# Recurrent heads of a hybrid block: scans that restart behind each chunk's middle, decays and logarithms in PSUM, and a new order of the work

## The chip, the cores and the metric

The program runs on all 8 cores of one Trainium2 chip, one batch element on each core, with no traffic between cores. The metric is the device time in microseconds (us) of the slowest core, from a program's start to its end. Every core has five instruction streams, each in its own order: TensorE (PE; its weight loads are shown as PEld), VectorE (DVE), ScalarE (ACT), GpSimd (POOL) and SyncE (SP), which here only issues DMAs. They wait for one another through semaphores.

## What is computed

Two layers over 2048 latent tokens of width 1024 and 256 context tokens. The even layer has four differential softmax attention heads beside four bidirectional recurrent (HGRN2) heads; the odd layer has gated spatial mixing beside a short convolution. The change lies in the recurrent heads. Of the reference, cut down:

```python
def hgrn_gates(f_raw, lb):
    f = lb + (1.0 - lb) * jax.nn.sigmoid(f_raw)
    return 1.0 - f, jnp.log(f)                       # k, log_f

def step(S, inp):                                    # chunks of 64 tokens
    qb, kb, vb, gb = inp
    G = jnp.cumsum(gb, axis=2)
    decay = jnp.exp(jnp.where(mask, G[t] - G[s], -jnp.inf))
    A = jnp.einsum('bhtk,bhsk,bhtsk->bhts', qb, kb, decay)
    o = A @ vb + (qb * jnp.exp(G)) @ S
    S_new = jnp.exp(G_last) * S + (kb * jnp.exp(G_last - G)).T @ vb

o = scan(q, k_f, v, g_f) + flip(scan(flip(q), flip(k_b), flip(v), flip(g_b)))
y = rms_norm(o, hgrn_g) * silu(gate)                 # then y @ w_out, residual
```

## The kernel before

The even layer's projections for attention come first (45 to 195 us of the trace), then attention (to 478 us), then the recurrent heads (478 to 836 us), then output projection, residual and the odd layer's gated part ("tail"), then the convolution part.

**Work of the recurrent heads.** Keys and states lie with the 128 key channels on the partitions and tokens along the columns. A head's 2304 tokens are one context block of 256 and four blocks of 512. A *pair* is one block in the forward direction (d=0) and one in the backward direction (d=1): pair p of a head takes blocks p and (5-p) mod 5, so there are 5 pairs a head and 20 in all, numbered a = 5h+p; the pairs with p=0 have half the columns. A pair passes through these pieces, named as in the code:

- `f`: TensorE projects the two forget inputs (2 x 8 matmuls, L769). ScalarE turns them into the gate with Exp, Ln, Exp (L892, L896, L900), and later into log f (`lf`, Ln, L907).
- `scan`: VectorE sums the logs inside each chunk of 64 (L1051, L1053).
- `mid`: VectorE takes the sums at each chunk's middle and edges with seven small operations (L981 to L992), GpSimd subtracts the middle from the whole block (L1094).
- `E`: ScalarE makes the state's factors (L918), q's decay exp(+) (L924) and k's decay exp(-) (L925); GpSimd multiplies k by its decay (`kg`, L1102), VectorE multiplies q by its decay (`qg`, L1033).
- `T`: TensorE transposes kg (L786), ScalarE copies it out (L881). `A`: TensorE forms the scores of the chunks (L796), VectorE masks and copies them (L1001).
- `U0`, `U1`: TensorE forms the states' updates of four chunks for each direction (L816), VectorE carries the states on, one operation a chunk and direction (L1020), GpSimd scales them for the outputs (`Smid`, L1120). Every wait of the U matmuls on S0 and S1 is a wait for L1020 of the group before.
- `O`: for a finished block TensorE adds scores times values and states times q (L829, L835) and ScalarE squares it (L941). `SS`: TensorE sums the squares over channels (L855), ScalarE takes Ln and Exp (L947, L949); `fin`: VectorE and GpSimd normalize and gate (L1058, L1108).
- Once only: `v` (18 tiles of values, L749, copied by ScalarE, L868), `gate` (16 blocks through Silu, L758, L872), `q` (four blocks a head, L777, copied by ScalarE, L932), `ada` (16 small products for the next layer's modulation, L843; its weights are loaded by GpSimd's queue, L129), `mods`, and `wo` (eight output weights times the gate, VectorE, L1062).

**What sets the order.** Nothing is scheduled by a tool. `hgrn_order` walks over steps s = 0, 1, ...; in step s each engine issues the pieces of its own row of the table `HGRN_STEP`, in that row's order (the rows of before are the removed lines of the diff below), and `step_events` says which pair a piece handles in this step. Before: `f`, `lf`, `scan` handle pair s; `mid`, `E`, `qg` handle pair s-1; `T`, `A`, `U` handle pair s-2. `outputs_of` puts a head's four outputs, two at a time, into two consecutive steps. `HgrnUses` gives each piece its PSUM bank: a piece that writes a bank waits until the piece before it in that bank was read. Ahead of step 0 stand 13 value tiles and 4 gates, and inside `f` of pair 0 `stage_end` makes all engines wait for one another. At the end, SyncE first loads the output weights (`sp_wo0`), each behind the `wo` that frees its place, and then the first rows of x (`sp_tail`).

## Time and profile before

| what | value |
|---|---|
| median of 3 runs | 1193.18 us (1192.44 to 1195.61) |
| profiled execution, first to last instruction | 1192.8 us on its slowest core (1186.7 to 1192.8 over the cores) |
| granted TensorE clock, mean of the cores | 0.934 to 0.940 |
| busy over the span | PE 84%, DVE 58%, ACT 57%, POOL 42% |
| chain that ended last | PE 63%, DVE 14%, "issue" 9%, DMA 5%, ACT 5%, POOL 3% |

The page gives the profiled execution no time of its own beside the span of its instructions; 1192.8 us is 0.4 us under the median, so sums made on the trace carry over to the median with 0.4 us added. Each core's trace is read by engine: an engine that is busy for nine tenths of a stretch bounds it, and where none is, the order in which the engines wait for one another does. Shares over the whole span mix the stages and say nothing on the recurrent heads.

### The profile page before, as it was taken

To read this page: it belongs to the slowest core of one execution; us is meant where nothing else is said; L and a number is where in the kernel's file an instruction comes from. 1 tells how busy PE (TensorE), PEld (TensorE's weight loads), DVE (VectorE), ACT (ScalarE), POOL (GpSimd) and SP (SyncE) were. 2 spreads that over 40 slices of the span, in tenths; PEclk is the share of its full clock that TensorE was granted. 3 is DMA by queue.
4 is the path that set the end of the run, shared out by engine and by line. 5 is a ranking of instruction groups with operands and counts; after the bars stand their busy time and mean duration, and the time that the engine had idled before them with its cause. 6 is when DMAs were issued, how large, how long until landed. Compare 5 with 4: busy or idle time off the path is not lost.

```text
span 1192.8 us, 21809 instructions; the slowest of 8 cores (1186.7 to 1192.8 us)
## 1 busy us (share of the span) xinstructions
PE 1004.8 (84%) x7453; PEld 529.0 (44%) x7453; DVE 688.1 (58%) x1500; ACT 684.5 (57%) x985; POOL 504.4 (42%) x475
## 2 busy tenths in 40 slices
PE   1589999999999999998785765734799997899998
PEld 0244554555565556444343343422344443344443
DVE  3359896244334433225979989896476664255343
ACT  1056666999999999368777585852234443222200
POOL 2279995111111111124857766685345453123100
PEclk9899999999999999998798796966799998899999
DMA  9971210400000000244241411157933324420168
GB/s 206 156 161 54 72 36 1 72 2 1 2 16 2 2 2 2 54 54 54 37 63 19 63 19 19 20 109 169 236 102 106 110 90 106 71 71 19 71 212 281
DMA packets 44797, 87.64 MB, mean 73 GB/s; under 512 B 4848, under 2 KB 29584, under 8 KB 43536
## 3 DMA queue, kind: packets, MB, share of 16 engines
q0 software_dynamic: 26544, 29.36, 17.0%
q1 hardware_dynamic: 18144, 56.89, 15.3%
q8 instruction: 60, 0.98, 0.3%
q14 instruction: 49, 0.40, 0.1%
HBM read 98.81 MB, written 16.79 MB: 97 GB/s over the span
## 4 chain that ended last, share of the span: by engine, by line
PE 63%; DVE 14%; issue 9%; DMA 5%; ACT 5%; POOL 3%; DVEq 1%; another core or an unknown queue 0%; ACTq 0%; POOLq 0%; SPq 0%
PE psum L477 13%; PE psum L1414 9%; PE psum L441 8%; PE psum L1249 6%; PE psum L1423 5%; DMA arena<-ada_w 3%; PE psum L777 3%; PE psum L749 2%; PE psum L285 2%; PE psum L288 2%; PE psum L758 2%; DVE arena L1020 2%; DMA arena<-x 2%; PE psum L299 2%; PE psum L293 2%
## 5 line engine op out<-in xcount | busy, mean ns | idle before, releaser
L492 ACT ACTIVATE arena<-psum 128x1024 bf16<-128x1024 f32 x288 | 266.2, 1108 | 7.9 <-PE psum L477 7.9
L477 PE MATMUL psum<-arena 128*128 128x129 bf16 x2304 | 184.1, 222 | 8.2 <-DVE arena L510 6.0
L477 PEld LDWEIGHTS psum<-arena 128*128 128x128 bf16 x2304 | 131.7, 98 | 77.0 <-issue 62.0
L441 PE MATMUL psum<-arena 64*128 64x512 bf16 x576 | 112.5, 388 | 2.0 <-DVE arena L364 1.2
L1414 PE MATMUL psum<-arena 128*128 128x512 bf16 x512 | 112.9, 384 | 0.0
L548 POOL TENSOR_TENSOR arena<-arena 128x4 f32<-128x4 f32 x16 | 16.1, 1008 | 218.4 <-DVE arena L532 218.4
L1120 POOL TENSOR_TENSOR arena<-arena 128x512 bf16<-128x512 f32 x64 | 87.4, 1385 | 29.4 <-DVE arena L1020 29.4
L1249 PE MATMUL psum<-arena 128*128 128x512 bf16 x384 | 87.9, 386 | 0.0
L1414 PEld LDWEIGHTS psum<-arena 128*128 128x128 bf16 x512 | 50.6, 99 | 61.8 <-issue 2.8
L1020 DVE SCALAR_TENSOR_TENSOR arena<-arena,psum 128x128 f32<-128x128 f32 x272 | 73.3, 339 | 7.9 <-PE psum L816 4.5
L816 PE MATMUL psum<-arena 64*128 64x128 bf16 x288 | 18.0, 256 | 69.2 <-DVE arena L1020 59.0
L769 PE MATMUL psum<-arena 128*128 128x512 bf16 (+1 forms) x320 | 72.6, 386 | 1.4 <-ACTq L109 1.4
L1222 PE MATMUL psum<-arena 128*128 128x512 bf16 x256 | 61.4, 396 | 4.8 <-POOL arena L1108 4.8
L1509 POOL TENSOR_TENSOR arena<-arena 128x512 bf16<-128x512 f32 x16 | 26.1, 1629 | 92.8 <-DVE arena L1481 92.8
L390 POOL TENSOR_TENSOR arena<-arena 128x1024 bf16<-128x1024 f32 x18 | 42.4, 2356 | 39.3 <-DVE arena L340 39.1
L1102 POOL TENSOR_TENSOR arena<-arena 128x512 bf16<-128x512 f32 (+1 forms) x40 | 48.2, 1218 | 25.4 <-ACT arena L925 16.9
L510 DVE COPY arena<-psum 128x390 f32<-128x390 f32 (+1 forms) x48 | 21.9, 512 | 63.2 <-PE psum L477 63.2
L538 DVE COPY arena<-psum 128x512 bf16<-128x512 bf16 x16 | 6.8, 425 | 89.1 <-PE psum L452 89.1
L1249 PEld LDWEIGHTS psum<-arena 128*128 128x128 bf16 x384 | 37.6, 99 | 43.3 <-issue 3.1
L1283 ACT ACTIVATE arena<-arena 128x1024 bf16<-128x1024 f32 x16 | 16.9, 1058 | 68.0 <-DVE arena L1321 68.0
L1423 PE MATMUL psum<-arena 128*128 128x512 bf16 x256 | 55.4, 379 | 0.0
L402 POOL TENSOR_TENSOR arena<-arena 128x16 f32<-128x16 f32 (+1 forms) x18 | 50.0, 2775 | 12.6 <-DVE arena L357 12.6
(189 smaller groups left out, 1987.7 us busy)
## 6 DMA issues: line engine op xcount, KB each, us to landing
arena<-x SPq DMA_DIRECT2D x32, 512.0 KB, 4.6
out<-arena SPq DMA_DIRECT2D x32, 512.0 KB, 5.2
arena<-ada_w POOLq DMA_DIRECT2D x16, 512.0 KB, 5.8
arena<-out SPq DMA_DIRECT2D x16, 512.0 KB, 5.7
arena<-ada_w POOLq DMA_DIRECT2D x4, 1024.0 KB, 31.7
arena<-even_w_A POOLq DMA_DIRECT2D x4, 1024.0 KB, 57.6
arena<-even_w_out SPq DMA_DIRECT2D x8, 512.0 KB, 6.5
arena<-odd_w_D POOLq DMA_DIRECT2D x4, 1024.0 KB, 13.2
```

The source lines that it names most:

```text
L402: pool.tensor_tensor(out=k.qrs[t % 2][:, lo:16], in0=k.qss[t % 2][:, lo:16], in1=k.mh[:, lo:16], op=ALU.pow).then_inc(s["qrs"], 1)
L441: mm = pe.matmul(k.bank(3 + 2 * (g % 2) + m), lhsT=k.qkT[rows, 4 + b // 4, j * 128:(j + 1) * 128], rhs=k.qkT[rows, b // 4, q0:q0 + 512], s ...
L477: mm = pe.matmul(acc_of(k, m, t)[:, 0:129], lhsT=k.Et[g % 3][:, m * 512 + t * 128:m * 512 + (t + 1) * 128], rhs=k.vaug[:, j, b // 4, 0:129 ...
L492: e = act.activation(out=k.Et[g % 3], in_=k.psum[:, 3 + 2 * (g % 2):5 + 2 * (g % 2), :].rearrange("p b n -> p (b n)"), func=AF.Exp)
L769: mm = pe.matmul(k.bank(u.bank)[:, 0:nt], lhsT=k.wB[h % 2][:, 1 + d, c, :], rhs=k.hT[:, c, t0:t0 + nt], start=(c == 0), stop=(c == 7))
L1020: dve.scalar_tensor_tensor(out=k.Vin[d][:, cn % 8, :], in0=k.Vin[d][:, c % 8, :], scalar=k.m[d][:, c:c + 1], in1=pu, op0=ALU.mult, op1=ALU ...
L1102: pool.tensor_tensor(out=k.kg[d][:, 0:nt], in0=k.sig[par][d][:, 0:nt], in1=k.lf[par][d][:, 1:1 + nt], op=ALU.mult).then_inc(s["kg"], 1)
L1120: pool.tensor_tensor(out=k.Smid[d][:, c0 - 4:c0, :], in0=k.Vin[d][:, c0 % 8:c0 % 8 + 4, :], in1=k.m[d][:, c0:c0 + 4].unsqueeze(2).to_broad ...
L1222: mm = pe.matmul(k.bank(u.bank), lhsT=k.yT[:, c, t * 128:(t + 1) * 128], rhs=k.o_wo[c][:, n * 512:(n + 1) * 512], start=(c == 0), stop=(c ...
L1249: mm = pe.matmul(k.bank(u.bank), lhsT=k.h1[:, c, i * 128:(i + 1) * 128], rhs=k.wC[:, g, c, :], start=(c == 0), stop=(c == 7))
L1414: mm = pe.matmul(k.bank(u.bank), lhsT=k.wD[j][:, g, c, :], rhs=k.h1[:, c, b * 512:(b + 1) * 512], start=(c == 0), stop=(c == 7))
L1423: mm = pe.matmul(k.bank(u.bank), lhsT=k.yT[:, c, i * 128:(i + 1) * 128], rhs=k.o_wo[c][:, n * 512:(n + 1) * 512], start=(c == 0), stop=(c ...
```

## The change

- `smask`, which restarts the sum, is zero at column 32 of each chunk instead of column 0, and both directions' scans run forward from the last value of the block before. What stands in the buffer `Hb` at a chunk's middle is then the exponent of the state's factor itself; the seven small operations of `mid` go, and one Exp (`M`, with one more of a single column, "joint") takes their place on ScalarE.
- GpSimd subtracts the middle from one half of each chunk only (`sub`).
- log f is written into the PSUM bank of `f` (so `f` of the next pair waits for the scan, semaphore G), and the scan reads it there. q's decay is written into the banks 2 and 3, which `A` uses too, so it waits for VectorE's copy of the `A` before; `qg` reads it there.
- All 16 gates stand ahead of step 0; 18 value tiles in steps 0 to 3 (5, 5, 4, 4), copied by VectorE; in steps 2 and 3 they all go through bank 7.
- `T` and `A` move one step forward, to pair s-1. One output a step instead of two, and a last head with two twice. In steps 3 and 4 of a head (s mod 5) the output stands first on TensorE.
- `q`, `T`, `ada`, `SS` share one bank, the one of 6 and 7 that the current output leaves free. `ada` moves to steps 4 to 17, and ScalarE copies it.
- `stage_end` goes; constants and head weights are loaded or made during attention. At the end `sp_joint` loads three output weights, x, the modulation rows and constants, and then the other output weights; `wo` moves two steps forward. The arena is laid out anew for this.

The core of the diff:

```diff
-V_ORDER = (0, 1, 2, 3, 4, 5, 14, 15, 16, 17, 6, 7, 12, 13, 8, 9, 10, 11)
-V_FIRST = 13
-V_STEP = (0, 0, 1, 2, 2)
-GATES_FIRST = 4
-GATE_STEP = (0, 1, 2, 2, 3, 3, 4, 4, 5, 5, 6, 6)
+V_ORDER = (0, 1, 2, 3, 16, 17, 4, 5, 14, 15, 6, 7, 12, 13, 8, 9, 10, 11)
+V_STEP = (0, 0, 0, 0, 0, 1, 1, 1, 1, 1, 2, 2, 2, 2, 3, 3, 3, 3)
+Q_STEP = ((1, 4), (2,), (3,), (), ())
 
 HGRN_STEP = {
-    "pe": (("v", 0), ("gate", 0), ("f", 0), ("T", 0), ("ada", 0), ("U0", 0), ("q", 0), ("A", 0), ("mods", 0), ("O", 0), ("U1", 0), ("SS", 0)),
-    "act": (("v", 0), ("gate", 0), ("T", 0), ("f", 0), ("E", 0), ("mods", 0), ("O", 0), ("q", 0), ("lf", 0), ("SS", 0)),
-    "dve": (("mid", 0), ("ada", 0), ("U0", 0), ("A", 0), ("qg", 0), ("scan", 0), ("U1", 0), ("fin", 0)),
-    "pool": (("mid", 0), ("ada", 0), ("E", 0), ("U0", 0), ("U1", 0), ("fin", 0)),
+    "pe": ("O_early", "U0", "f", "U1", "v", "O_late", "q0", "T", "A", "q1", "ada", "mods", "SS"),
+    "act": ("M", "SS_prev", "E0", "f0", "E1", "f1", "ln", "lf", "O", "q0", "T", "q1", "ada", "mods"),
+    "dve": ("mods", "U0", "A_prev", "qg", "fin_prev", "U1", "v", "scan", "wo"),
+    "pool": ("load", "sub", "kg", "U0", "fin_prev", "U1", "ada"),
 }
 
 
 def outputs_of(s):
...
+    h, r = divmod(s - 6, 5)
+    if 0 <= h < 3 and r < 4:
+        return [(h, (2, 1, 4, 3)[r])]
+    if h == 3 and r < 2:
+        return [(3, b) for b in ((2, 3), (1, 4))[r]]
...
+    a1, a2 = s - 1, s - 2
+    if name in ("f", "f0", "f1", "ln", "lf", "scan"):
+        if 0 <= s < N_PAIRS:
+            yield name, s, 0
+    elif name in ("q0", "q1"):
+        if 0 <= s < N_PAIRS:
+            blocks = Q_STEP[s % 5]
+            if len(blocks) > int(name[1]):
+                yield "q", s // 5, blocks[int(name[1])]
...
+    elif name in ("M", "E0", "E1", "sub", "kg", "qg", "T", "A"):
+        if 0 <= a1 < N_PAIRS and (name not in ("qg", "A") or a1 % 5):
+            yield name, a1, 0
+    elif name == "A_prev":
+        if 0 <= a2 < N_PAIRS and a2 % 5:
+            yield "A", a2, 0
...
+    elif name == "wo":
+        for c in range(8):
+            if s == N_PAIRS + c // 3:
+                yield "wo", c, 0
+    elif name in ("O_early", "O_late"):
+        if (name == "O_early") == (s % 5 >= 3):
+            for h, b in outputs_of(s):
+                yield "O", h, b
+    else:
+        for h, b in outputs_of(s - 1 if name.endswith("_prev") else s):
+            yield name.replace("_prev", ""), h, b
...
+    def free_bank(self):
+
+        return 6 if self.n_out == 0 else 6 + (self.n_out - 1) % 2
...
+        elif what == "v":
+            n = self.n_v
+            self.n_v += 1
+            self.of[what, a, i] = bk.take((7, 2, 3)[n % 3] if V_STEP[n] < 2 else 7)
         elif what == "T":
...
+            self.of["T", a] = bk.take(self.free_bank())
         elif what == "A":
-            self.of["A", a, 0] = bk.take(3)
-            self.of["A", a, 1] = bk.take(7)
+            for d in range(2):
+                self.of["A", a, d] = bk.take(2 + d)
         elif what == "f":
-            self.of["f", a, 0] = bk.take(0)
-            self.of["f", a, 1] = bk.take(1)
-        elif what == "q":
-            self.of["q", a, 0] = bk.take(0)
-            self.of["q", a, 1] = bk.take(1)
-        elif what == "ada":
-            self.of["ada", a] = bk.take(6 + a % 2)
-        elif what == "mods":
-            self.of["mods", a] = bk.take(2)
+            for d in range(2):
+                self.of["f", a, d] = bk.take(d, 0)
+        elif what in ("q", "ada", "mods"):
+            self.of[what, a, i] = bk.take(self.free_bank())
         elif what == "O":
-            self.of["O", a, i] = bk.take((6, 7)[self.n_out % 2])
+            self.of["O", a, i] = bk.take(7 - self.n_out % 2)
             self.of["n", a, i] = self.n_out
             self.n_out += 1
         elif what == "SS":
-            self.of["SS", a, i] = bk.take((2, 3)[self.of["n", a, i] % 2])
+            self.of["SS", a, i] = bk.take(self.free_bank() if a < 3 else self.of["n", a, i] % 2)
...
+def act_decays(k, of, a, d):
+    act, w, s = k.act, k.w["act"], k.s
+    h, p, par = a // 5, a % 5, a % 2
+    nt = 512 if p else 256
+    sa = 1.0 if d == 0 else -1.0
+    H = k.Hb[par][:, d, 1 - d:1 - d + nt]
+    w.wait_ge(s["sub"], 2 * a + d + 1)
+    w.wait_ge(s["kg"], 2 * (a - 1) + d + 1)
+    act.activation(out=k.Em[d][:, 0:nt], in_=H, func=AF.Exp, scale=-sa, bias=k.lbv[:, 3, d, h:h + 1]).then_inc(s["Em"], 1)
+    if p:
+        u = of["A", a, d]
+        w.wait_ge(s["free%d" % u.bank], u.before)
+        act.activation(out=k.bank(u.bank), in_=H, func=AF.Exp, scale=sa).then_inc(s["Ep"], 1)
...
+        elif what == "M":
+            nch = nt // 64
+            if a >= 4:
+                h4, g4 = (a - 4) // 5, pair_groups((a - 4) % 5)[-1]
+                for d in range(2):
+                    w.wait_ge(s["S%d" % d], 35 * h4 + min(35, 4 * (g4 + 1)))
+                    w.wait_ge(s["Smid%d" % d], 8 * h4 + g4)
+            w.wait_ge(s["G"], 2 * (a + 1))
+            mids = k.Hb[par][:, :, 1:513].rearrange("p d (c l) -> p d c l", l=64)[:, :, 0:nch, 31:32]
+            act.activation(out=k.mt[a % 4][:, 0:16].rearrange("p (d c) -> p d c", d=2)[:, :, 0:nch].unsqueeze(3), in_=mids, func=AF.Exp).then_inc(s["mid"], 1)
+            if p:
+                w.wait_ge(s["sub"], 2 * a)
+                w.wait_ge(s["mid"], a + 1)
+                act.activation(out=k.mt[a % 4][:, 16:17], in_=k.Hb[1 - par][:, 1, 0:1], func=AF.Exp, scale=-1.0, bias=k.Hb[par][:, 1, 512:513]).then_inc(s["joint"], 1)
...
+                first = 0.0
+                if d:
+                    first = k.Hb[par][:, 1, 0:1]
+                elif p:
+                    before = 256 if p == 1 else 512
+                    first = k.Hb[1 - par][:, 0, before:before + 1]
                 w.wait_ge(s["lf"], 2 * a + d + 1)
-                w.wait_ge(s["sub"], 2 * a - 1 + d)
-                w.wait_ge(s["qg"], qg_done(a - 1) if a else 0)
-                if d == 0:
-                    dve.tensor_tensor_scan(out=k.G[0][:, 0:nt], data0=k.smask[:, 0:nt], data1=lf[:, 1:1 + nt], initial=0.0, op0=ALU.mult, op1=ALU.add).then_inc(s["G"], 1)
-                else:
-                    dve.tensor_tensor_scan(out=k.G[1][:, 0:nt], data0=lf[:, 0:nt], data1=k.smask[:, 0:nt], initial=0.0, op0=ALU.add, op1=ALU.mult).then_inc(s["G"], 1)
+                w.wait_ge(s["Em"], 2 * (a - 1) - 1 + d)
+                w.wait_ge(s["Ep"], qg_done(a - 2) - 1 + d if a >= 2 and (a - 2) % 5 else 0)
+                w.wait_ge(s["G"], 2 * a - 1 if a else 0)
+                dve.tensor_tensor_scan(out=k.Hb[par][:, d, 1:1 + nt], data0=k.smask[:, 0:nt], data1=k.bank(d)[:, 0:nt], initial=first, op0=ALU.mult, op1=ALU.add).then_inc(s["G"], 1)
...
+        elif what == "sub":
+            w.wait_ge(s["mid"], a + 1)
             for d in range(2):
-                G3 = k.G[d][:, 0:nt].rearrange("p (c l) -> p c l", l=64)
-                out = k.lf[par][d][:, 1:1 + nt].rearrange("p (c l) -> p c l", l=64)
-                pool.tensor_tensor(out=out, in0=G3, in1=G3[:, :, 31:32].to_broadcast([128, nch, 64]), op=ALU.subtract).then_inc(s["sub"], 1)
-        elif what == "E":
+                n = 32 + d
+                H = k.Hb[par][:, d, 1 - d:1 - d + nt].rearrange("p (c l) -> p c l", l=64)
+                pool.tensor_tensor(out=H[:, :, 0:n], in0=H[:, :, 0:n], in1=H[:, :, n - 1:n].to_broadcast([128, nch, n]), op=ALU.subtract).then_inc(s["sub"], 1)
...
-def sp_wo0(k):
+def sp_joint(k):
     sp, w, s = k.sp, k.w["sp"], k.s
     w.wait_ge(s["sg"], 2 * N_PAIRS)
-    for c in range(8):
-        if c >= 3:
-            w.wait_ge(s["wo0"], c - 2)
-        sp.dma_start(out=k.o_stg[c % 3], in_=k.ewout_d[c * 128:(c + 1) * 128, :]).then_inc(s["wos%d" % (c % 3)], 16)
-
-
-def sp_tail(k):
-    sp, w, s = k.sp, k.w["sp"], k.s
-    uh = hgrn_uses(k.bk["sp"])
-    us, uc = TailUses(k.bk["sp"]), ConvUses(k.bk["sp"])
+    for c in range(3):
+        sp.dma_start(out=k.o_stg[c], in_=k.ewout_d[c * 128:(c + 1) * 128, :]).then_inc(s["wos%d" % c], 16)
     w.wait_ge(s["kg"], 2 * N_PAIRS)
     for t in range(2):
         sp.dma_start(out=k.o_xt[t], in_=k.x_d[t * 128:(t + 1) * 128, :]).then_inc(s["oxt%d" % t], 16)
-    for u in uh.of["U", N_PAIRS - 1, 8]:
-        w.wait_ge(s["full%d" % u.bank], u.full)
+    w.wait_ge(s["Ep"], qg_done(N_PAIRS - 1))
     sp.dma_start(out=k.bc1, in_=k.mods_d[0, D:3 * D].partition_broadcast(128)).then_inc(s["bc1"], 16)
-    w.wait_ge(s["fin"], 16)
     sp.dma_start(out=k.wsF, in_=k.ws_d.rearrange("t (g s) -> t g s", g=4)).then_inc(s["cconst"], 16)
     sp.dma_start(out=k.tailc, in_=k.tailc_d).then_inc(s["cconst"], 16)
     sp.dma_start(out=k.vgS, in_=k.vg_d.partition_broadcast(128)).then_inc(s["cconst"], 16)
+    for c in range(3, 8):
+        w.wait_ge(s["wo0"], c - 2)
+        sp.dma_start(out=k.o_stg[c % 3], in_=k.ewout_d[c * 128:(c + 1) * 128, :]).then_inc(s["wos%d" % (c % 3)], 16)
+    w.wait_ge(s["fin"], 16)
     sp.dma_start(out=k.gate_bc[1], in_=k.mods_d[0, 3 * D:4 * D].partition_broadcast(128)).then_inc(s["gate_bc"], 16)
...
-    smask[:, ::64] = 0.0
+    smask[:, 32::64] = 0.0
```

**TensorE around the sums of squares, before**, in step 7, from head 0's first two outputs on, and into step 8 (L829 and L835 are an output, L855 a sum of squares, L769 `f`):

```order
L829 MATMUL psum<-arena 128x128 [waits free6]
L829 MATMUL psum<-arena 128x128 x7
L835 MATMUL psum<-arena 128x64 [waits Smid0,Smid1]
L835 MATMUL psum<-arena 128x64 x15
L829 MATMUL psum<-arena 128x128 [waits free3,free7]
L829 MATMUL psum<-arena 128x128 x7
L835 MATMUL psum<-arena 128x64 [waits Smid0]
L835 MATMUL psum<-arena 128x64 x15
L855 MATMUL psum<-arena 128x512 [waits osq] x2
L769 MATMUL psum<-arena 128x512 [waits free0]
```

The sums of squares stand behind both outputs, and `f` of the next pair follows at once.

**TensorE at the same place, after**, from step 7's `ada` into step 8 (L869 is `ada`, L882 the sum of squares, L855 and L861 an output, L842 `U0`, L794 `f`):

```order
L869 MATMUL psum<-arena 128x1 [waits wa21,free7]
L869 MATMUL psum<-arena 128x1 x15
L882 MATMUL psum<-arena 128x512 [waits osq,free7]
L855 MATMUL psum<-arena 128x128 [waits free7]
L855 MATMUL psum<-arena 128x128 x7
L861 MATMUL psum<-arena 128x64 [waits Smid0]
L861 MATMUL psum<-arena 128x64 x15
L842 MATMUL psum<-arena 128x128 [waits S0,S1]
L842 MATMUL psum<-arena 128x128 x7
L794 MATMUL psum<-arena 128x512 [waits G]
L794 MATMUL psum<-arena 128x512 x7
L794 MATMUL psum<-arena 128x512 [waits G]
```

`ada` and the sum of squares wait for the same bank (free7), one behind the other, and in step 8 the output stands ahead of `U0`, which stands ahead of `f`. The output's bank is the one from which ScalarE reads the sum of squares.

**ScalarE, after**, from the end of step 7 through the front of step 8 (L989 squares an output, L976 copies q, L927 the transposes, L980 `ada`; L959 and L963 are the state's factors, L995 and L997 the norm's Ln and Exp, L901 k's decay, L905 q's decay, L890 the gate's first Exp):

```order
L989 ACTIVATE arena<-psum 128x512 [waits full6]
L976 COPY arena<-psum 128x512 [waits full7]
L927 COPY arena<-psum 128x1024 [waits full7,full4,full5]
L980 COPY arena<-psum 128x2 [waits full7]
L959 ACTIVATE arena<-arena 128x16 [waits S0,Smid0,S1,Smid1,G]
L963 ACTIVATE arena<-arena 128x1 [waits mid]
L995 ACTIVATE arena<-psum,arena 128x512 [waits full7]
L997 ACTIVATE arena<-arena 128x512 [waits free7]
L901 ACTIVATE arena<-arena 128x512 [waits sub,kg]
L905 ACTIVATE psum<-arena 128x512 [waits free2]
L890 ACTIVATE arena<-psum 128x512 [waits full0]
L901 ACTIVATE arena<-arena 128x512 [waits sub,kg]
```

The gate's first Exp of a direction now stands behind that direction's decays, and q's decay waits for free2 or free3, which is VectorE's copy of the scores of the pair before.

**VectorE, after**, at the front of step 8 (L1041 carries a state on, L1021 copies the scores, L1054 is `qg`):

```order
L1041 SCALAR_TENSOR_TENSOR arena<-arena,psum 128x128 [waits full4,full5,mid,joint,S0]
L1041 SCALAR_TENSOR_TENSOR arena<-arena,psum 128x128 [waits S1]
L1041 SCALAR_TENSOR_TENSOR arena<-arena,psum 128x128 [waits S0]
L1041 SCALAR_TENSOR_TENSOR arena<-arena,psum 128x128 [waits S1]
L1041 SCALAR_TENSOR_TENSOR arena<-arena,psum 128x128 [waits S0]
L1041 SCALAR_TENSOR_TENSOR arena<-arena,psum 128x128 [waits S1]
L1041 SCALAR_TENSOR_TENSOR arena<-arena,psum 128x128 [waits S0]
L1041 SCALAR_TENSOR_TENSOR arena<-arena,psum 128x128 [waits S1]
L1021 TENSOR_TENSOR arena<-psum,arena 128x512 [waits full2,full6]
L1021 TENSOR_TENSOR arena<-psum,arena 128x512 [waits full3,full7]
L1054 TENSOR_TENSOR arena<-arena,psum 128x512 [waits free6,Ep]
L1054 TENSOR_TENSOR arena<-arena,psum 128x512 [waits free7,Ep]
```

The copies that free banks 2 and 3 stand behind the eight operations of `U0`.

## Rows read from the trace of the kernel before

**Rows 1.** stretches: length; busy us PE, PEld, DVE, ACT, POOL; clock, DMA, GB/s

```profile
478.20:580.90 102.70, 91.93 (x557) 44.63 (x556) 42.73 (x116) 67.69 (x114) 37.34 (x42) 0.93 0.41 57
580.90:653.90 73.00, 50.09 (x450) 28.38 (x447) 63.87 (x136) 54.65 (x101) 51.30 (x45) 0.88 0.24 34
653.90:726.40 72.50, 47.01 (x404) 26.36 (x404) 65.88 (x136) 47.71 (x90) 48.81 (x45) 0.83 0.29 41
726.40:794.30 67.90, 45.23 (x389) 25.02 (x389) 63.03 (x137) 45.09 (x84) 48.94 (x41) 0.80 0.18 40
794.30:835.90 41.60, 16.62 (x161) 10.77 (x162) 28.86 (x61) 11.31 (x19) 26.73 (x21) 0.62 0.73 152
835.90:857.70 21.80, 15.36 (x60) 6.66 (x61) 7.05 (x9) 3.32 (x5) 6.82 (x7) 0.72 1.01 248
```

**Rows 2.** grouped instructions, 580.9 to 794.3 us: count, busy us, mean ns; VectorE

```profile
L1020 DVE SCALAR_TENSOR_TENSOR arena<-arena,psum 128x128 f32<-128x128 f32 x205 | 55.2, 339 | 4.4 <-PE psum L816 1.7 <-issue 1.7 <-ACT arena L918 0.5
...
L1033 DVE TENSOR_TENSOR arena<-arena 128x512 bf16<-128x512 f32 x24 | 37.5, 1597 | 0.6 <-ACT arena L924 0.6
...
L1053 DVE TENSOR_TENSOR_SCAN arena<-arena 128x512 f32<-128x512 f32 x13 | 22.7, 1749 | 0.0
...
L1001 DVE TENSOR_TENSOR arena<-psum,arena 128x512 bf16<-128x512 f32 x24 | 15.4, 683 | 4.6 <-PE psum L796 4.6
```

**Rows 3.** the same view and stretch, ScalarE

```profile
L907 ACT ACTIVATE arena<-arena 128x512 f32<-128x512 f32 x24 | 18.3, 817 | 0.0
...
L925 ACT ACTIVATE arena<-arena 128x512 f32<-128x512 f32 x24 | 17.1, 712 | 0.0
L896 ACT ACTIVATE arena<-arena 128x512 f32<-128x512 f32 x24 | 16.1, 733 | 0.0
...
L924 ACT ACTIVATE arena<-arena 128x512 f32<-128x512 f32 x24 | 15.0, 624 | 5.9 <-POOL arena L1094 5.9
L900 ACT ACTIVATE arena<-arena 128x512 f32<-128x512 f32 x24 | 13.9, 635 | 0.0
...
L881 ACT COPY arena<-psum 128x1024 bf16<-128x1024 bf16 x13 | 13.2, 1013 | 27.7 <-PE psum L786 27.7
L892 ACT ACTIVATE arena<-psum 128x512 f32<-128x512 f32 x24 | 13.1, 605 | 0.0
...
L947 ACT ACTIVATE arena<-psum,arena 128x512 f32<-128x512 f32 x12 | 8.2, 680 | 0.5 <-PE psum L855 0.5
...
L932 ACT COPY arena<-psum 128x512 f32<-128x512 f32 x12 | 6.5, 592 | 1.2 <-PE psum L777 1.1
```

**Rows 4.** the same view and stretch, TensorE

```profile
L777 PE MATMUL psum<-arena 128*128 128x512 bf16 x96 | 27.9, 456 | 1.3 <-ACT arena L892 1.3
...
L855 PE MATMUL psum<-arena 128*128 128x512 f32 x24 | 13.1, 673 | 0.0
L816 PE MATMUL psum<-arena 64*128 64x128 bf16 x216 | 13.1, 251 | 52.2 <-DVE arena L1020 44.3 <-ACT arena L881 7.8
...
L786 PE MATMUL psum<-arena 128*128 128x128 bf16 x116 | 9.5, 225 | 2.7 <-POOL arena L1102 2.7
...
L835 PE MATMUL psum<-arena 128*128 128x64 bf16 x192 | 7.8, 195 | 0.0
...
L829 PE MATMUL psum<-arena 128*128 128x128 bf16 x96 | 7.3, 219 | 9.3 <-DVE arena L1001 8.8 <-DVE arena L1038 0.6
...
L843 PE MATMUL psum<-arena 128*128 128x1 bf16 x160 | 5.3, 163 | 2.0 <-DVE arena L1058 1.8 <-DMA arena<-ada_w 0.3
```

**Rows 5.** the same view, 478 to 514 us, the value tiles' matmuls

```profile
L749 PE MATMUL psum<-arena 128*128 128x512 bf16 x120 | 26.4, 379 | 0.0
```

**Rows 6.** timeline (start us, us), transposes and their copy on ScalarE

```profile
650.33 0.61 PE L786 MATMUL psum<-arena 128*128 128x128 bf16 x8
...
651.14 1.01 ACT L881 COPY arena<-psum 128x1024 bf16<-128x1024 bf16 x1 [1.91 <-PE psum L786]
```

**Rows 7.** timeline of VectorE, the tail's third tile

```profile
857.03 1.29 DVE L1321 TENSOR_TENSOR arena<-psum,arena 128x512 f32<-128x512 f32 x2 [2.76 <-DMA arena<-x]
```

441 lines of the change are left out of this document (202 added, 239 removed).

## The prediction

> **What bounds the kernel now.** I read the page first for the stages and then the recurrent heads alone, by stretches of one head [rows 1]. Heads 1, 2 and 3 (from the end of pair 4's scan at 580.9 us to the end of pair 19's at 794.3) take 73.0, 72.5 and 67.9 us: 213.4 us, or 14.2 a step. VectorE is busy 63.9, 65.9 and 63.0 us of them, about nine tenths; ScalarE 45 to 55, GpSimd 49 to 51, TensorE 45 to 50. So VectorE bounds these heads: ahead of these groups it idles little [rows 2]. TensorE's clock there is granted at 0.80 to 0.88, a mixture of its two levels, as it idles between short pieces. In the first stretch TensorE is busy 91.9 of 102.7 us and bounds it, with values and gates. In the last two stretches, 41.6 and 21.8 us, no engine is full: the first is a chain through all engines, and in the second the DMA share is 1.01 and VectorE waits for x [rows 7].
>
> **What the change takes from VectorE.** The seven small operations go. The scan and q's product read one operand from PSUM. Now, with both in SBUF, the product takes 1.60 us and the backward scan 1.75; the copy of the scores, with one operand in PSUM and as many columns, takes 0.68 [rows 2]. I take 0.7 for the product, and for a scan, which lies between the 0.68 and its own 1.75, 1.2; the other end is that it keeps 1.75. The Trainium skill (SBUF — State Buffer, "Who interferes with whom") has a VectorE instruction with two SBUF inputs held up by a GpSimd one that reads SBUF. The rows of 1.60 and 0.68 agree. By that rule scans leave the contention; without it the sum below is 6 us longer, for they lie on the path in steps 1 to 3 and 5 alone. All this makes VectorE light, some 40 us a head. It is then no bound, and what counts is the order.
>
> **Heads 1 to 3.** I follow the loop by the listings of the built order, which show each wait. A hand-over between engines costs 0.2 us (650.94 to 651.14 [rows 6]). Where operations overlap I divide a group's busy time by its count. The step is measured from the end of the forward log f of one pair to that of the next.
>
> a) *Tail of the step before.* Second log f 0.76, output squared 0.54 (as L932), copy of the transposes 1.01, `ada` 0.53, its copy 0.2 (an estimate; between 0 and 0.54), sum of squares 1.09 [rows 3, 4]: 4.1 and three hand-overs, **4.7**. All of this is serial, since the transposes, `ada` and the sum of squares share a bank. Where a q stands ahead in that bank, q's copy 0.54, the transposes' 0.63 and two hand-overs come in: **6.3**.
> b) *Output first* (s mod 5 of 3 and 4). Its bank waits for ScalarE's Ln of the sum of squares, 0.68, then 1.26 for the output, two hand-overs: **2.3**.
> c) `U0` 0.49, eight states at 0.27 = 2.15, one copy of the scores 0.64, q's decay 0.62, two hand-overs: **4.3** [rows 2 to 4]. q's decay cannot start earlier, as it overwrites the scores that VectorE copies behind the states.
> d) Gate's Exp 0.55, the other direction's decays 1.33, Exp 0.55, two Ln 1.34, two Exp 1.16, log f 0.76: **5.7** [rows 3]; for pair 0 with half the columns 4.2.
>
> Step 3: 6.3+2.3+4.3+5.7 = 18.6. Step 4: 4.7+2.3+4.3+5.7 = 17.0. Step 0: 4.7+4.3+4.2 = 13.2. Step 1 has no output before it, but two q in one bank: log f 0.5, copy 0.54, transposes 0.63, copy 1.01, q's matmuls 2.3 (27.9/12 [rows 4]), copy 0.54, `ada` 0.53, `f` of both directions 3.6, Exp 0.55, the 3.3 from Ln to log f, and eight hand-overs: 15.1. Step 2 (no scores to copy, half a copy of transposes): 4.7 to the sum of squares, 5.1 for the norm's Ln and Exp (1.3), both decays (2.7) and both Exps (1.1), 3.3, 1.4 of hand-overs: 14.4. A head takes 78.3, three 234.9. Step 5 has no sum of squares before it (-2.2); twice two `ada` stand in one step (+2.3). **235.0 against 213.4: +21.6.** GpSimd's DMA issue for the next `ada`'s weights comes ahead of its subtraction now, about 1 us, but in the shadow of a and b except in step 1. With hand-overs of 0.1, and warm matmuls, it would be 11 less; with TensorE at 1.2 GHz in all short pieces, 8 more.
>
> **Head 0.** Now it ends at 580.9. Sixteen gates and five value tiles (eight matmuls, 1.76 [rows 5]) and half an `f` keep TensorE busy from 478.2 to 517, the scan ends at 519. Step 1 has two more q, `f`, five tiles, a copy of 0.8 and two scans: 17.8. In steps 2 and 3 the four tiles go through bank 7 alone, so each after the first costs 1.76, a copy of 0.6 and two hand-overs, 2.75, on VectorE's way to the scan. Step 2: 18.4. Step 3 has U0, copies, `qg` and U1 ahead of them: 21.8. Step 4: 11.8, as step 5 of the next head with the full gate. End 588.8: **+8**. What is saved (ScalarE's switches between function tables, the common wait) is inside this: TensorE and that ring hide it. I take +8 between +2 and +12.
>
> **The joint.** From the last scan to the last gated output: 41.6 now. After it, one step less, but VectorE does three weights (`wo`) ahead of the last states and three ahead of the last norms: 14.2 to the last `U0`, then states, copies, states 5.6, GpSimd 2.1, the outputs 2.5, square, sum, Ln and Exp, norm, gating and the second output 6.1, hand-overs 1.6, beside one more `wo` group: 32 to 36. The weights' loads now stand behind x, the modulation rows and constants on SyncE's queue, beside the odd layer's 3 MB on GpSimd's; if they come late VectorE waits in front of the norms, up to 42. I take 36.5: **-5.1**. Then from the first output projection to the odd layer's first projection 21.8 now; x and the modulation rows will be there, and what remains is the chain through ScalarE, GpSimd and VectorE, about 16.3: **-5.5**; the other end is no gain. Attention, tail and convolution have the same operations: nothing.
>
> Sum: 1192.8 + 8 + 21.6 - 5.1 - 5.5 = 1211.8; with the 0.4 to the median, **1212 us**.
>
> **Rivals.**
>
> *Faster: the relief of VectorE comes through.* If TensorE and ScalarE reach `U0` and the decays when the scans end, a and b vanish into the scans. A step is then set by ScalarE's own work, some 12 us full and 10 for the half ones with waits, 58 a head: 3 x (71.1 - 58) = 39 less instead of 21.6 more, so 1151. It decides once a step averages under 14.4 (my 15.7 against the 14.2 of now, less what the joint returns). For it: VectorE's nine tenths. Against it: each link of a to c is a printed wait, and none is VectorE's load. The Trainium skill (Perfetto Trace Analysis, "Identifying the Most-Contended Engine") says to relieve the engine with the highest occupancy first, which is what this change does; a head would then drop to the next engine's time.
>
> *Slower yet: the joint stalls on DMA.* VectorE waits for weights 3 to 7 in front of the norms, and nothing is gained there: 1212 + 5.1 + 5.5, or about 1222. For it: the DMA share is already 0.73 and 1.01 in these stretches [rows 1]. Against it: the last weights are asked for as early as now.
>
> *No change.* Hand-overs near 0.1, head 0 at +2: 1192 to 1197.
>
> That the change does less than it says is excluded by the built order.
>
> **How the numbers follow.** Forecast (a loop through a to d, 1201 to 1220) 0.60; DMA at the joint 0.16; no change 0.10; relief comes through 0.14. A measurement of this kernel tells 0.3%, 3.6 us, from nothing. Slower by more than that 0.76, within it 0.10, faster 0.14. The range reaches over the forecast's bounds and the joint's, 1230, and down past no change to part of a relief, 1184; the full relief lies outside.
>
> **What would show it.** Right: VectorE busy near 40 us a head in heads of 75 to 80; ScalarE's q decay (L905) idle before it for VectorE's L1021; TensorE's L855/L842 behind L882 and L995; steps of 17 to 19 us where the output stands first; value tiles 2.7 us apart in steps 2 and 3. Wrong: heads under 70 us, ScalarE without idle time ahead of L905, scans still 1.7 us long, or a joint over 42 us.

## The result, and the profile after

The changed kernel takes 1238.4 us (median of 4 runs, 1236.5 to 1238.7) against 1193.2 for the kernel before beside it (1192.4 to 1195.6): a ratio of 1.0374, 95% interval 1.0356 to 1.0391. It is slower, as forecast, but by 45 us in place of 19. One run of the kernel before took 1259.8 us and is left out, and in several of the runs below some cores were held at a lower clock for a stretch, in the kernel before as well, so the experiments are compared by the median of their cores.

The same stretches as in [rows 1], of the slowest core: from the first work to the end of pair 4's scan, to those of pairs 9, 14 and 19, to the last gated output, and to the odd layer's first projection. The columns are those of [rows 1].

```profile
478.20:591.00 112.80, 93.05 (x519) 43.39 (x516) 47.28 (x109) 50.16 (x91) 26.18 (x33) 0.96 0.09 10
591.00:667.60 76.60, 52.11 (x431) 27.66 (x426) 41.87 (x100) 47.38 (x90) 41.94 (x45) 0.79 0.34 46
667.60:749.50 81.90, 55.83 (x456) 29.78 (x454) 42.34 (x101) 48.91 (x94) 43.92 (x47) 0.75 0.37 49
749.50:831.40 81.90, 56.02 (x431) 29.39 (x429) 43.02 (x103) 49.07 (x94) 40.74 (x44) 0.75 0.20 35
831.40:882.40 51.00, 17.92 (x154) 11.76 (x152) 27.39 (x49) 12.62 (x21) 20.73 (x18) 0.60 0.76 183
882.40:903.10 20.70, 16.84 (x59) 7.05 (x60) 5.89 (x8) 3.31 (x5) 6.92 (x8) 0.70 0.70 178
```

| stretch | before, us | after, us | change | forecast of the change |
|---|---|---|---|---|
| to the end of head 0's scans (at) | 580.9 | 591.0 | +10.1 | +8 |
| heads 1 to 3 | 213.4 | 240.4 | +27.0 | +21.6 |
| joint, to the last gated output | 41.6 | 51.0 | +9.4 | -5.1 |
| to the odd layer's first projection | 21.8 | 20.7 | -1.1 | -5.5 |
| the rest | 335.1 | 334.4 | -0.7 | 0 |
| sum | 1192.8 | 1237.5 | +44.7 | +19.0 |

Of the 25.7 us that the forecast lacks, the joint and the stretch behind it hold 18.9, the heads 5.4 and head 0 2.1; the rest gives 0.7 back. VectorE is busy 41.9, 42.3 and 43.0 us a head in place of 63 to 66, so it was relieved as foreseen, and the heads got longer all the same. TensorE's granted clock in these heads was 0.80 to 0.88 and is now 0.75 to 0.79.

Groups of instructions between 591.0 and 831.4 us (count, busy us, mean ns, idle time of the engine just before them and its releasers), to set beside [rows 2 to 4]:

```profile
L1041 DVE SCALAR_TENSOR_TENSOR arena<-arena,psum 128x128 f32<-128x128 f32 x204 | 55.3, 342 | 71.0 <-PE psum L842 57.1 <-ACT arena L959 13.3 <-POOL arena L1136 0.5
...
L1076 DVE TENSOR_TENSOR_SCAN arena<-arena,psum 128x512 f32<-128x512 f32 (+1 forms) x31 | 34.6, 1158 | 12.8 <-ACT psum L949 11.9 <-issue 0.8
...
L882 PE MATMUL psum<-arena 128*128 128x512 f32 x23 | 23.3, 1114 | 7.6 <-ACT arena L980 4.0 <-ACT arena L927 3.2 <-ACT arena L984 0.5
...
L1054 DVE TENSOR_TENSOR arena<-arena,psum 128x512 bf16<-128x512 f32 x24 | 16.5, 687 | 14.1 <-ACT psum L905 14.0
...
L905 ACT ACTIVATE psum<-arena 128x512 f32<-128x512 f32 x24 | 14.2, 593 | 30.9 <-DVE arena L1021 30.9
...
L869 PE MATMUL psum<-arena 128*128 128x1 bf16 x240 | 8.4, 165 | 19.7 <-ACT arena L927 16.5 <-ACT arena L976 2.5 <-ACT arena L980 0.8
...
L995 ACT ACTIVATE arena<-psum,arena 128x512 f32<-128x512 f32 x11 | 7.6, 687 | 16.8 <-PE psum L882 16.8
```

VectorE's product takes 0.69 us where it took 1.60. TensorE's sum of squares (L882, two records each) is busy 23.3 us for 12 of them, 1.94 each, where L855 of before took 13.1 for 12, 1.09. ScalarE stands idle 30.9 us ahead of q's decay (L905) for VectorE's copy of the scores, as was printed in the order, and TensorE 16.5 ahead of `ada` for ScalarE's copy of the transposes in the same bank.

One step 4 of a head (s mod 5 = 4, the last one of head 1) shows the loop whole (timeline: start us, us):

```profile
648.54 1.00 ACT L927 COPY arena<-psum 128x1024 bf16<-128x1024 bf16 x1
...
649.69 0.56 PE L869 MATMUL psum<-arena 128*128 128x1 bf16 x16 [2.44 <-ACT arena L927]
650.34 0.16 ACT L980 COPY arena<-psum 128x2 f32<-128x2 f32 x1 [0.80 <-PE psum L869]
...
650.65 2.05 PE L882 MATMUL psum<-arena 128*128 128x512 f32 x2 [0.40 <-ACT arena L980]
...
652.79 0.69 ACT L995 ACTIVATE arena<-psum,arena 128x512 f32<-128x512 f32 x1 [1.53 <-PE psum L882]
...
653.62 1.01 PE L855 MATMUL psum<-arena 128*128 128x128 bf16 x8 [0.93 <-ACT arena L995]
...
655.42 0.61 PE L842 MATMUL psum<-arena 64*128 64x128 bf16 x8
...
655.96 5.35 PE L794 MATMUL psum<-arena 128*128 128x512 bf16 x16
...
656.45 2.16 DVE L1041 SCALAR_TENSOR_TENSOR arena<-arena,psum 128x128 f32<-128x128 f32 x8 [6.33 <-PE psum L842]
...
658.52 1.28 DVE L1021 TENSOR_TENSOR arena<-psum,arena 128x512 bf16<-128x512 f32 x2
...
659.30 0.60 ACT L905 ACTIVATE psum<-arena 128x512 f32<-128x512 f32 x1 [4.49 <-DVE arena L1021]
...
661.44 0.58 ACT L890 ACTIVATE arena<-psum 128x512 f32<-128x512 f32 x1
...
665.19 2.45 DVE L1076 TENSOR_TENSOR_SCAN arena<-arena,psum 128x512 f32<-128x512 f32 x2 [0.16 <-issue]
```

Each row begins where the one before it ends, less a hand-over: transposes copied, `ada`, its copy, the sum of squares, its Ln, the output that takes its bank, `U0`, the states, the copy of the scores, q's decay. Beside them `f` takes 5.35 us (3.63 at 606.8, two steps into this head), so that the second gate Exp (661.44) could not have been much earlier here. The clock granted during that sum of squares was 0.50, the lower of the two levels, 1.2 GHz:

```profile
650.60:652.80 2.20, 2.05 (x2) 0.50 (x2) 0.00 (x0) 0.53 (x3) 1.98 (x3) 0.50 0.11 8
```

The joint, VectorE and the queues:

```profile
828.04 2.29 SPq L1178 DMA_DIRECT2D arena<-even_w_out  x3
...
831.06 0.62 POOL L1167 DMA_DIRECT2D arena<-odd_w_C  x1
...
839.48 0.83 SPq L1181 DMA_DIRECT2D arena<-x  x2
...
840.41 0.46 SPq L1183 DMA_DIRECT2D arena<-mods  x1
...
843.67 26.74 SPq L1189 DMA_DIRECT2D arena<-even_w_out  x5
...
866.97 1.23 DVE L1085 TENSOR_TENSOR arena<-arena 128x1024 bf16<-128x1024 f32 x1 [14.60 <-DMA arena<-even_w_out]
```

SyncE's queue asked for weights 0 to 2 at 828, GpSimd's for the odd layer's 3 MB at 831.06, and then x (839.48) and the modulation rows (840.41) came before weights 3 to 7 (from 843.67). VectorE was ready for weight 3 at 852.4 and stood 14.60 us, until 23.3 us after the request (843.67 to 866.97); the norms' products (L1081, at 871.09) are behind it.

Behind the joint, the kernel before (first line), the changed kernel on its slowest core (second) and the changed kernel on core 1 (third):

```profile
848.11 1.28 DVE L1339 SCALAR_TENSOR_TENSOR arena<-arena 128x1024 f32<-128x1024 f32 x1 [5.17 <-DMA arena<-mods]
```

```profile
896.87 6.07 PE L1236 MATMUL psum<-arena 128*128 128x512 bf16 x16
```

```profile
890.25 3.62 PE L1236 MATMUL psum<-arena 128*128 128x512 bf16 x16
```

VectorE's wait for the modulation rows is gone. But TensorE's 16 matmuls for the third tile, which stand ahead of the odd layer's first projection, take 6.07 us on the slowest core at a granted clock of 0.58, where the kernel before took 4.65 at 0.78 and core 1 takes 3.62 at 1.00.

### The profile page after: what moved, and what is told of

Same layout as the page of the kernel before. It is cut to its first block, busy times and chain, and to the rows that moved or that the text cites. A ratio compares the mean times of both kernels' runs of the same rounds, so it can differ in the third digit from the quotient of the medians.

```text
span 1237.5 us, 21680 instructions; the slowest of 8 cores (1229.2 to 1237.5 us)
## 1 busy us (share of the span) xinstructions
PE 1028.5 (83%) x7453; PEld 535.1 (43%) x7453; DVE 624.1 (50%) x1379; ACT 665.2 (54%) x967; POOL 466.4 (38%) x475
## 3 DMA queue, kind: packets, MB, share of 16 engines
q1 hardware_dynamic: 18144, 56.89, 14.4%
## 4 chain that ended last, share of the span: by engine, by line
PE 65%; DVE 9%; issue 9%; ACT 8%; DMA 6%; POOL 2%; another core or an unknown queue 0%; DVEq 0%; ACTq 0%; POOLq 0%; SPq 0%
PE psum L464 13%; PE psum L1428 9%; PE psum L428 7%; PE psum L1263 6%; PE psum L1437 4%; DMA arena<-ada_w 3%; PE psum L772 3%; PE psum L794 3%; PE psum L782 2%; PE psum L882 2%; PE psum L272 2%; PE psum L275 2%; PE psum L286 2%; PE psum L280 2%; DMA arena<-even_w_out 2%
## 5 line engine op out<-in xcount | busy, mean ns | idle before, releaser
L1041 DVE SCALAR_TENSOR_TENSOR arena<-arena,psum 128x128 f32<-128x128 f32 x272 | 73.7, 342 | 77.6 <-PE psum L842 62.7
L552 POOL TENSOR_TENSOR arena<-arena 128x4 f32<-128x4 f32 x16 | 16.1, 1008 | 216.9 <-DVE arena L521 216.9
L1263 PE MATMUL psum<-arena 128*128 128x512 bf16 x384 | 87.1, 384 | 0.0
L794 PE MATMUL psum<-arena 128*128 128x512 bf16 (+1 forms) x320 | 78.7, 409 | 0.0
L1136 POOL TENSOR_TENSOR arena<-arena 128x512 bf16<-128x512 f32 x64 | 67.1, 1073 | 3.7 <-DVE arena L1041 3.7
L1523 POOL TENSOR_TENSOR arena<-arena 128x512 bf16<-128x512 f32 x16 | 26.1, 1630 | 92.1 <-DVE arena L1495 92.1
L377 POOL TENSOR_TENSOR arena<-arena 128x1024 bf16<-128x1024 f32 x18 | 42.4, 2354 | 37.3 <-DVE arena L327 37.2
L1263 PEld LDWEIGHTS psum<-arena 128*128 128x128 bf16 x384 | 37.4, 99 | 42.7 <-issue 2.1
L1110 POOL TENSOR_TENSOR arena<-arena 128x256 f32<-128x256 f32 (+3 forms) x40 | 22.5, 586 | 81.6 <-ACT arena L959 81.3
```

What stands on the lines that cost most here:

```text
L794: mm = pe.matmul(k.bank(u.bank)[:, 0:nt], lhsT=k.wB[h % 2][:, 1 + d, c, :], rhs=k.hT[:, c, t0:t0 + nt], start=(c == 0), stop=(c == 7))
L1041: dve.scalar_tensor_tensor(out=k.Vin[d][:, cn % 8, :], in0=k.Vin[d][:, c % 8, :], scalar=m_of(k, a, d, c), in1=pu, op0=ALU.mult, op1=ALU.a ...
L1136: pool.tensor_tensor(out=k.Smid[d][:, c0 - 4:c0, :], in0=k.Vin[d][:, c0 % 8:c0 % 8 + 4, :], in1=m_of(k, a, d, c0, 4).unsqueeze(2).to_broad ...
L1263: mm = pe.matmul(k.bank(u.bank), lhsT=k.h1[:, c, i * 128:(i + 1) * 128], rhs=k.wC[:, g, c, :], start=(c == 0), stop=(c == 7))
```

## The experiments

The experiments are compared by stage: for every core of the profiled execution the ends of the scans (L1076), the last gated output (L1124) and the first projection of the odd layer (L1263) give the lengths, and the table has the median over the 8 cores. r3 is the mean step with s mod 5 = 3 from step 5 on, from the end of one pair's forward scan to that of the next. Spans are medians of the cores, some 3 us under the slowest core in the changed kernel. e17 is the kernel of e16, traced again.

| kernel | head 0 ends | heads 1-3 | joint | behind it | span | r0 r1 r2 r3 r4 |
|---|---|---|---|---|---|---|
| before | 581.5 | 213.4 | 41.4 | 20.7 | 1190.1 | 13.9 12.7 14.9 13.3 16.3 |
| after | 590.4 | 240.6 | 49.6 | 19.5 | 1234.6 | 13.5 15.3 14.8 19.1 17.5 |
| e1 | 590.2 | 240.5 | 41.5 | 20.2 | 1226.5 | as after |
| e2 | 587.3 | 229.0 | 48.9 | 19.6 | 1217.6 | 12.0 14.4 14.8 18.0 16.7 |
| e3 | 588.6 | 240.8 | 48.7 | 19.8 | 1233.7 | 12.1 14.8 15.5 19.0 18.8 |
| e4 | 590.1 | 237.5 | 49.1 | 19.5 | 1230.3 | 13.4 14.9 15.1 18.5 17.0 |
| e5 | 590.7 | 240.5 | 52.4 | 19.5 | 1236.5 | as after |
| e6 | 589.9 | 232.3 | 49.5 | 20.4 | 1225.1 | 13.8 14.6 16.1 17.1 15.9 |
| e7 | 594.4 | 259.3 | 47.6 | 20.0 | 1255.2 | 13.0 17.4 17.0 22.5 16.6 |
| e8 | 594.4 | 224.1 | 46.6 | 20.1 | 1223.6 | 12.5 15.5 13.8 18.4 14.5 |
| e9 | 589.6 | 241.4 | 35.2 | 33.1 | 1233.3 | as after |
| e10 | 586.6 | 216.2 | 33.6 | 33.6 | 1204.3 | 12.3 13.9 16.3 15.6 13.9 |
| e11 | 589.8 | 240.4 | 49.2 | 19.5 | 1231.4 | as after |
| e12 | 583.8 | 218.5 | 42.0 | 20.2 | 1196.6 | 14.5 11.8 14.6 14.6 17.4 |
| e13 | 583.8 | 241.5 | 49.2 | 19.6 | 1231.9 | as after |
| e14 | 586.4 | 211.5 | 41.2 | 19.8 | 1191.9 | 12.0 14.4 14.9 15.3 13.7 |
| e15 | 579.7 | 215.2 | 40.7 | 19.5 | 1188.3 | 12.0 14.4 14.8 16.5 14.3 |
| e16 | 580.5 | 210.5 | 37.3 | 19.9 | 1181.5 | 12.0 13.8 14.7 15.6 14.0 |
| e17 | 581.6 | 212.3 | 39.2 | 20.1 | 1185.9 | 12.0 13.6 14.3 16.6 14.3 |

**Is VectorE the bound? (e11, e12)** One product of q is computed twice, in the changed kernel and in the kernel before.

```diff
+                if d == 0:
+                    dve.tensor_tensor(out=k.qg[...], ..., op=ALU.mult).then_inc(s["twice"], 1)
+                    w.wait_ge(s["twice"], qg_done(a) // 2)
                 dve.tensor_tensor(out=k.qg[...], ..., op=ALU.mult).then_inc(s["qg"], 1)
```

e11: 

> The changed kernel in which VectorE computes q's forward product twice, 16 times 0.7 us and a wait on its own semaphore more, with nothing else changed. Theory (VectorE is no longer the bound): within 4 us of the changed kernel, 1235 to 1243. Rival (its instructions lie on the path of the loop): 16 times 0.9 more, 1250 or more.

e12: 

> The kernel before with the same product twice, 16 times 1.4 to 1.6 us. Theory (VectorE at nine tenths bounds heads 1 to 3 of the kernel before): 18 to 26 us more, 1211 to 1219. Rival (its heads were bound by the order as well, and nine tenths says little): under 8 us more, under 1201.

After: nothing (heads 240.4 against 240.6). Before: the ratio is 1.0083 (1.0063 to 1.0103), 10 us on the slowest core and 6.5 in the median of the cores; the heads hold 5.1 of these (218.5 against 213.4), though the added product is busy 18.3 us in them:

```profile
L1034 DVE TENSOR_TENSOR arena<-arena 128x512 bf16<-128x512 f32 x12 | 18.3, 1521 | 0.0
```

So VectorE with its nine tenths bound the heads of before only in part: one us of its work cost 0.28 us there (5.1 by 18.3). The time, 1202.6, lies between the two expectations. If relief pays at the rate at which load costs, which is an argument and no run, 3 times 22 us less on VectorE are worth some 18 us and not 66. The mended order further down got less than that: e14 has VectorE relieved and heads of 211.5, 1.9 under those of the kernel before.

**The copy of the scores (e2)**

```diff
-    "dve": ("mods", "U0", "A_prev", "qg", "fin_prev", "U1", "v", "scan", "wo"),
+    "dve": ("mods", "A_prev", "U0", "qg", "fin_prev", "U1", "v", "scan", "wo"),
```

> The changed kernel with VectorE's copy of the scores ahead of U0's states instead of behind them. The forecast's term c makes it 2.15 us less in each of some 10 steps, 1217. By the trace of the changed kernel TensorE's second half of f ends at the same time as q's decay in steps 3 of a head, so the copy decides in steps 4 and 0 alone: 7 times 1.9, or 1225, between 1222 and 1231. Rival (q's decay is off the path): 1238. A head's step 4 would show it: 17.5 us now, 15.5 then.

Heads 229.0, 11.6 us less, head 0 3.1, the joint 0.7; the span falls by 17. Steps 0 give 1.5, step 1 0.9, step 3 1.1, step 4 0.8. That is more than the theory's 13 and less than the 21 of term c; the theory had not foreseen head 0. Of the steps with scores to copy, step 4, where `f` takes 5.35 us beside the copy, gives least. With the copy ahead, ScalarE's decays follow each other without a stop (core 1):

```profile
667.30 0.71 ACT L901 ACTIVATE arena<-arena 128x512 f32<-128x512 f32 x1
667.91 0.58 ACT L905 ACTIVATE psum<-arena 128x512 f32<-128x512 f32 x1
```

**The shared bank (e3, e4, e6)**

```diff
 e3: "pe":  (..., "O_late", "ada", "q0", "T", "A", "q1", "mods", "SS")
     "act": (..., "f1", "ada", "ln", "lf", "O", "q0", "T", "q1", "mods")
```

> The changed kernel with the ada matmuls ahead of q and T on TensorE, and ScalarE's copy of them ahead of the gate's logarithms. Theory (everything in the shared bank is serial, term a): the matmuls 0.57, the copy 0.16 and two hand-overs leave the end of a step and 0.16 comes in elsewhere, 1.0 us for each of 16, 1222 to 1226. Rival (the sum of squares is late for another reason, or the early copy makes ScalarE wait for TensorE as long): 1236 to 1240.

The heads stay (240.8): the rival. Steps 0 gain 1.4, steps 4, where two `ada` stand, lose 1.3, and step 3 is as before. The early `ada` waits for VectorE to free its bank, and ScalarE in front of its logarithms for it:

```profile
646.88 0.54 PE L869 MATMUL psum<-arena 128*128 128x1 bf16 x16 [1.49 <-DVE arena L1081]
647.51 0.16 ACT L980 COPY arena<-psum 128x2 f32<-128x2 f32 x1 [1.72 <-PE psum L869]
...
652.90 2.04 PE L882 MATMUL psum<-arena 128*128 128x512 f32 x2 [4.03 <-ACT arena L927]
```

```diff
 e4: -            if (name == "O_early") == (s % 5 >= 3):
     +            if name == "O_late":
```

> The changed kernel with the outputs behind U1 on TensorE in all steps, so that U0 and f no longer stand behind an output that waits for ScalarE's Ln of the sum of squares. Term b says 2.3 us in each of 7 steps and one more with two values: 1220 to 1223, and steps 3 and 4 of a head go from 19.1 and 17.5 to about 17 and 15.5. Rival (the output put behind U1 delays the square and the sum of squares by as much): 1236 to 1240.

Only 3.1 us in the heads; steps 3 and 4 fall by 0.6 and 0.5, not 2. The scores of the next head may not be copied before the output of the last one has read their place, so the second copy waits for the late output, and q's second decay for it (core 5):

```profile
655.70 0.63 PE L861 MATMUL psum<-arena 128*128 128x64 bf16 x16
656.44 0.69 DVE L1021 TENSOR_TENSOR arena<-psum,arena 128x512 bf16<-128x512 f32 x1 [2.85 <-PE psum L861]
...
657.23 0.60 ACT L905 ACTIVATE psum<-arena 128x512 f32<-128x512 f32 x1 [1.82 <-DVE arena L1021]
```

```diff
 e6: -            self.of["SS", a, i] = bk.take(self.free_bank() if a < 3 else ...)
     +            self.of["SS", a, i] = bk.take(4 if a < 3 else ...)
```

(The sum of squares then also waits for the states that were updated from bank 4.)

> The changed kernel with the sums of squares of heads 0 to 2 in bank 4, one of the two banks of the states' updates, in place of the shared bank. Theory (term b is the shared bank): the output that stands first no longer waits for ScalarE's Ln, 1.8 us less in each of 7 steps 3 and 4; U0 waits for that Ln in steps 2 and 0 instead, at most 0.8 each: 1229 to 1233. Rival (steps 3 and 4 end by f's second half whatever the output does): 1237 or more.

Steps 3 and 4 give 2.0 and 1.6, step 2 loses 1.3: heads 232.3, 8.3 less, as the theory had it. The early output starts beside the Ln now (652.71 against 653.01), and where `U0` comes first it waits for the Ln in its turn (670.74). In this kernel L886 and L999 are the sum of squares and its Ln:

```profile
650.86 2.06 PE L886 MATMUL psum<-arena 128*128 128x512 f32 x2
...
652.71 1.06 PE L855 MATMUL psum<-arena 128*128 128x128 bf16 x8
...
653.01 0.69 ACT L999 ACTIVATE arena<-psum,arena 128x512 f32<-128x512 f32 x1 [1.00 <-PE psum L886]
...
670.74 0.61 PE L842 MATMUL psum<-arena 64*128 64x128 bf16 x8 [0.93 <-ACT arena L999]
```

**`f` first (e7, e8)**

```diff
 e2, and: "pe": ("f", "O_early", "U0", "U1", ...)
          "act": ("M", "SS_prev", "E0", "f0", "f1", "ln", "E1", "lf", ...)
 e8 also: sums of squares in bank 4, and "SS" ahead of "ada"
```

> e2 (scores copied first) with f ahead of the early output and U0 on TensorE, and the backward decays behind the gate's Exp and Ln on ScalarE. Theory (the loop is the printed order, and no engine is full): each step loses the 2 to 3 us in which f waits behind the output and U0, heads of 68 to 72 in place of 75 to 78, time 1200 to 1208. Rival (U0 late moves the states, the scan and T behind them as much): no better than e2, 1218.

> e7 with the sums of squares in bank 4 and ahead of ada on TensorE. Theory (the shared bank holds up the end of each step): 1 us less than e7 in each of 12 steps, 1188 to 1197. Rival (the end of the step is hidden once f stands first): as e7 within 3 us.

Both theories missed. e7 is the slowest of all, its step 3 takes 22.5 us: the early output and `U0` stand behind `f` now, and the copy of the scores waits for that output, 45.3 us in all and up to 8.82 at once (groups of e7 between 595 and 850 us; timeline of its slowest core):

```profile
L1021 DVE TENSOR_TENSOR arena<-psum,arena 128x512 bf16<-128x512 f32 x24 | 15.9, 682 | 56.5 <-PE psum L861 45.3 <-PE psum L822 11.1
```

```profile
657.93 0.69 DVE L1021 TENSOR_TENSOR arena<-psum,arena 128x512 bf16<-128x512 f32 x1 [8.82 <-PE psum L861]
```

e8 is 32 us faster than e7, and not 12, so bank and order are no separate terms here; its heads (224.1) are still over 213. `f` first is no cure.

**The joint (e1, e5, e9)**

```diff
 e1, sp_joint (the loop moves up from below the constants):
     for c in range(3): ...                    # weights 0 to 2
+    for c in range(3, 8):
+        w.wait_ge(s["wo0"], c - 2)
+        sp.dma_start(out=k.o_stg[c % 3], ...)
     w.wait_ge(s["kg"], 2 * N_PAIRS)           # x, modulation rows, constants
 e5, also: -  if a == N_PAIRS:                 +  if a == N_PAIRS + 1:   (load_wC)
 e9, also: +  if a == N_PAIRS + 2: w.wait_ge(s["wo0"], 5)               (load_wC)
```

> The changed kernel (1238.4) with output weights 3 to 7 asked for directly behind weights 0 to 2 on SyncE's queue, ahead of x, the modulation rows and the constants. Theory (order on the queue): VectorE's wait of 14.6 us for weight 5 in front of the last norms goes, from the last scan to the last gated output 51.0 becomes 37 to 39, and the time 1225 to 1228. Rival (the odd layer's 3 MB on GpSimd's queue takes the DMA engines whatever SyncE's order is): the wait stays over 10 us, and the time is 1234 or more.

> e1 with the odd layer's 3 MB asked for one step later on GpSimd's queue (behind the states' scaling of step 20). In e1 weight 2 lands 25 us after its issue, beside those 3 MB, and VectorE waits 8.1 us for it ahead of the last states. Theory (order and crowding together): the wait goes, last scan to last gated output 41.5 becomes 36 to 38, time 1219 to 1223 (cores 1218 to 1222). Rival (the 3 MB come late for the odd layer instead): the 20 us behind it grow by as much, and the time stays at 1226.

> e1 with the odd layer's 3 MB asked for only when weight 7 has been asked for (GpSimd waits for VectorE's product of weight 4, at step 22). Theory (a weight lands late wherever those 3 MB are in flight beside it): no wait of VectorE for a weight over 2 us, last scan to last gated output 36 to 39 in place of 50; the 3 MB land some 25 us behind their issue, about when the odd layer's first projection wants them, so behind it 19 to 22: time 1224 to 1229. Rival (the queue is short of bandwidth for all of it, 8 MB in some 60 us): the wait appears ahead of the odd layer's first projection, sum of both stretches 68 or more, time 1235 or more.

(The load that VectorE waits for in the changed kernel is weight 3, not 5 as e1's text has it, and the 8.1 us for weight 2 that e5's text speaks of stand on one core; the others of e1 wait about 5 us for weight 3.) e1: 8.1 us less in the joint, about two thirds of what the theory gave. e5 loses this gain again (52.4), which neither its theory nor its rival had; weights 3 and 4 come in time, weight 5, asked for at 849.1, 1.2 us behind the 3 MB, lands at 873.6. e9: the joint falls to 35.2, what the forecast had without a stall (36.5), and the stretch behind it grows from 19.5 to 33.1, so that both take 68.3, as the rival had it. The waits of VectorE, first in e5, then in e9 (us in total, times, longest):

```profile
DVE arena L1085 <- DMA arena<-even_w_out: 17.6, 1, 17.6
```

```profile
DVE arena L1353 <- DMA arena<-mods: 19.3, 1, 19.3
```

Wherever the 3 MB are asked for, a load of half a megabyte asked for close to them lands 13 to 25 us after its request in place of 5.7 (e1 and e5), and the modulation rows 36 us after theirs (e9). Moving the request only chose who waits: a weight, or the modulation rows.

The landings of the single loads, each on the slowest core unless another is named, say what they wait for. The first load that SyncE asks for behind the 3 MB lands when these are through: weight 3 at 822.1 in the kernel before (the 3 MB at 821.0), x at 856.9 in the changed kernel (856.4), weight 3 at 855.5 in e1 (854.6, core 4), weight 5 at 873.6 in e5 (873.4). In the changed kernel weight 3 lands at 866.9, another 10 us later, as it stands behind x, the modulation rows and constants on its own queue. e1 took away this second part (8.1 us of the joint) and not the first.

**Head 0 (e13)**

```diff
-            ... bk.take((7, 2, 3)[n % 3] if V_STEP[n] < 2 else 7)
+            ... bk.take((7, 2, 3)[n % 3] if V_STEP[n] < 2 else 7 - n % 2)
```

> The changed kernel with the eight value tiles of steps 2 and 3 through banks 7 and 6 in turn. Theory (head 0 ends 10 us later since each of them waits for the copy of the one before, 2.9 us apart): six gaps of 1.0 us close, as far as f, not TensorE, ends the step: head 0 ends 3 to 6 us earlier, at 584 to 588, time 1233 to 1236. Rival (TensorE's own work and the copies' place behind U1 end these steps): 589 to 591 as now, time 1238.

Head 0 ends at 583.8, 6.6 us earlier: the theory, and a little over it. Head 0 was 8.9 us longer than in the kernel before, so some 2 us are left, and the copy of the scores gave 3.1 there as well (e2). The tiles through one bank, in the changed kernel, and the same four through two (core 2 of e13):

```profile
542.04 1.89 PE L772 MATMUL psum<-arena 128*128 128x512 bf16 x8
544.88 1.89 PE L772 MATMUL psum<-arena 128*128 128x512 bf16 x8 [0.94 <-DVE arena L1012]
```

```profile
541.84 7.07 PE L772 MATMUL psum<-arena 128*128 128x512 bf16 x31
```

**Put together (e10, e14, e15, e16, e17)**

e10 is e9, e2 and e6. e14 is e1, e2 and bank 4 only for the sums of squares whose next step begins with the output (`n % 4 in (1, 2)`); e15 adds e13; e16 asks for the 3 MB in thirds, and the odd layer waits for all three:

```diff
 e16: -            if a == N_PAIRS:
      +            if N_PAIRS <= a < N_PAIRS + 3:
                       w.wait_ge(s["sg"], 2 * N_PAIRS)
      -                load_wC(k)
      +                load_wC(k, a - N_PAIRS)      # out=k.wC[:, g], 1 MB
```

> e9 with VectorE's copy of the scores first (e2) and the sums of squares in bank 4 (e6). Theory (three separate causes): 12 us less from the joint, 14 to 18 from the copies, 2 to 8 from the bank: 1202 to 1210, heads of 72 to 75. Rival (the bank and the copies are the same wait): heads of 75 to 78 as in e2, 1211 or more. Either way above the kernel before, whose heads take 66 to 73.

> The joint of e1 with the scores copied first, and the sums of squares in bank 4 only where the next step begins with the output (so that U0 of the other steps no longer waits for the Ln, as it does in e10, whose step 2 takes 16.2 us). Theory: joint and stretch behind it 62, heads 2 and 3 of 71 to 74, step 2 back at 15, step 3 at 15.5: 1193 to 1201 by the cores. Rival (step 2's gain goes into the wait of the step behind it): heads as in e10, 1199 to 1205.

> e14 and e13 together. Theory (separate stretches): e14 less what e13 gives, 3 to 6 us: 1190 to 1197. Rival: e14 within 1 us.

> e15 with the odd layer's 3 MB in three loads of 1 MB, one a step (20, 21, 22). Theory (a request of 0.5 MB lands late since it shares the engines with one of 3 MB until that is through): the waits of VectorE for weights 3 to 7 fall under 2 us in all, last scan to last gated output 36 to 38 in place of 41.5, and 19 to 22 behind it: 4 us less than e15, and with 1186 to 1193 at the kernel before or under it. Rival (what counts is the sum of the bytes asked for): as e15, or the wait moves to the modulation rows as in e9 and e5.

e10: 1204.3, as the theory had it (its runs took 1210 to 1217), with step 2 at 16.3. e14: step 2 is back at 14.9 and step 3 at 15.3, heads 211.5. e15: head 0 at 579.7, 6.7 less; its heads came out 3.7 longer than e14's in the median, which mixes four cores with a mean granted clock of 0.94 (209.3 to 212.5 us) and four with 0.92 (218.0 to 219.6). e16: the joint falls from 40.7 to 37.3, and to 39.2 in the second trace of this kernel (e17), so the thirds give 1.5 to 3.4 us; nothing grows by as much behind it. VectorE's waits for weights, 7.5 us in the median of the cores in e15, are 3.3 in e16 and 5.0 in e17, and not under 2 as the theory had it: weight 5, asked for 1.2 us behind the second third, still lands with it (816.1 and 816.0, core 4), but 13.0 us after its request and not 24.5 as in e5. A third lands 13.7 us after its issue (the median of its two loads in the first view below, on core 4), the 3 MB of the changed kernel 25.3 (the second view; columns: KB each, median us to landing):

```profile
arena<-odd_w_C POOLq DMA_DIRECT2D x2, 1024.0 KB, 13.7
```

```profile
arena<-odd_w_C POOLq DMA_DIRECT2D x1, 3072.0 KB, 25.3
```

The Trainium skill (Perfetto Trace Analysis, "DMA Optimizations") says that splitting a DMA may allow some of its chunks to start sooner. Here the first third is asked for at the same place of the order as the 3 MB were; what comes sooner is the loads beside it. The Trainium skill (DMA: Bandwidth & Descriptors, "Measured (HBM→SBUF, 128 partitions, SWDGE, issued from GpSimd)") advises batches of 1 MiB and more, and the thirds still are of that size.

e16 measured 1188.1 to 1188.8 in three of its runs, 1199.8 and 1217.8 in the two others. Since 1188 would beat both kernels, it was measured again:

> The kernel of e16 again, in more rounds against the kernel before. Its undisturbed runs lay at 1188.1 to 1188.8, those of the kernel before at 1192.2 to 1193.5. Theory (the change pays 4 to 5 us once its order is mended): ratio 0.994 to 0.998, the interval below 1. Rival (e16's runs were a lucky chip): 0.999 to 1.003.

1190.4 us against 1196.9 for the kernel before beside it: 0.9947, interval 0.9933 to 0.9960. So with its order mended the change gives half a percent. Its heads take what those of the kernel before took (212.3 against 213.4), although VectorE is busy for 42 us in each of them, and not for 64 (e16, core 4; columns as in [rows 1]). TensorE's clock is granted at 0.83 to 0.87 there, where the changed kernel has 0.75 to 0.79:

```profile
647.30:717.00 69.70, 48.94 (x452) 27.27 (x456) 42.22 (x102) 48.97 (x94) 43.97 (x47) 0.87 0.44 58
```

## Why the prediction was wrong

The direction was right and so was, for the heads, the reason for it, a loop of printed waits that no engine's load bounds. The range was not: 1238 lies above 1230.

*What VectorE loses* was sized well: the product 0.69 (forecast 0.7), the scan 1.25 to 1.28 (1.2), 42 us a head (40). That VectorE "bounds these heads" of the kernel before, and the reading by which nine tenths make a bound, were too strong; in e12 an added microsecond cost 0.28 there.

*Heads 1 to 3*, +27.0 against +21.6. Steps 0 to 4 take 13.5, 15.3, 14.8, 19.1 and 17.5 us; the forecast had 13.2, 15.1, 14.4, 18.6 and 17.0 (counted at the log f, as it counts, the first two are 13.1 and 15.7). Every sign holds: L905 idles for L1021, 30.9 us; L855 stands behind ScalarE's Ln; step 3 is the longest. Mis-sized was the sum of squares in term a, 1.09 us from [rows 4]; it takes 2.05, nearly twice, at a granted clock of 0.50, or some 1 us for each of the 12 in these heads. The text had 8 us for TensorE at 1.2 GHz as a bound and took none of it; other parts came out shorter, so 5.4 were left. Terms b and c exist, but they are not sums to be taken off one by one: removing b alone gave 3.1 in place of some 16 (e4), since another wait, of the scores' copy for the output, stood right behind it, and removing c alone 11.6 of 21 (e2). Taken together and with the right banks they are 29 us (e14: 211.5 against 240.6), all of the excess over the kernel before and 2 more. These edits also let the clock granted in the heads rise, to 0.83 to 0.87 (e16), and how much of the 29 us came that way was not taken apart.

*Head 0*, +10.1 against +8, inside its bounds. Its main cause, four tiles through one bank, 2.8 us apart, is shown by e13, which gave back 6.6 us.

*The joint* is the step that failed: "I take 36.5: -5.1", then "-5.5". The chain without a stall was right, since e9 has 35.2. But the loads did not come. The rival "the joint stalls on DMA" named the place and the engine, and held it to "up to 42", the time of before, with a chance of 0.16; it went to 51.0. The step's argument, "the last weights are asked for as early as now", looked at the time of the request and not at what was in flight: weights 3 to 5 stood behind x and the modulation rows, 2 MB, and beside the 3 MB, which in the kernel before had been asked for 17 us ahead of weight 3 and here 13 us. With the cap at 42 the range could not hold what happened. "x and the modulation rows will be there" held, but the -5.5 built on it did not: 21.8 became 20.7. The wait for x of [rows 7] was not on the path, as TensorE ran the third tile's matmuls until 857.5 all the same and began the odd layer's first projection behind them. The wait for the modulation rows was 5.17 us for VectorE, and 2.9 of them lay on the path, since GpSimd's small operation ahead of it ended at 845.2 (844.63 and 0.58). Of these, the third tile took back 1.4 (6.07 against 4.65). On cores 1 and 3, where it takes 3.62, the stretch takes 17.0, near the forecast's 16.3 (of the 3.7 us between, this tile holds 2.4 and the two before it 1.1). What the term left out is TensorE's clock.

That the two causes of a late landing, order on the queue and the large request beside it, act together is shown by e1, e5, e9 and e16. Which share the size of a single request has, as against the bytes in flight, was not taken apart further: e16 changes both when the bytes come and how large one request is. Why e7 loses as much as it does beyond the copy's wait stays open too.

## What to carry to other kernels

A busy share of nine tenths is a suspicion, not a price: add a known amount of work to that engine and see what it costs before relieving it. In a loop of waits across engines, price edits by trying them together: the second wait behind a removed one can take most of the gain (e4: 3.1 of 16 us). And for loads near a deadline write down, for each, the bytes asked for since the last idle moment of the queues, on all queues; a large request that nobody waits for can be cut up, so that those with a deadline are held for a shorter time beside it; here this gave 1.5 to 3.4 us.

## What the hardware did that was not expected

A load of 0.5 MB that lands 5.7 us after its issue when little is in flight took 24.5 us when it was asked for 1.2 us behind one request of 3 MB on another queue (e5: weight 5), and landed 0.2 us after that one. 1 MB of modulation rows asked for 1.5 us ahead of the 3 MB took 36 us (e9, 856.6 to 892.4). The sum of squares, in fp32, takes 2.05 us at a granted clock of 0.50 and took 1.09 in the kernel before, and the 16 matmuls of `f` take 5.35 in one step and 3.63 in another. In this loop TensorE stands idle before each of its short pieces (2.44 us ahead of `ada`, 0.40 ahead of the sum of squares), and the pieces that follow at the lower clock are those on the path.
